# Recurrent branch of a hybrid layer: three slots for each channel tile, VectorE's steps one and two slots behind ScalarE's

## What was changed

Each channel tile of the recurrence gets three slots instead of two or three. VectorE's step one comes one slot behind ScalarE's gates and step two two slots behind; before, they came in the same slot and one behind. VectorE convolves tile 0 ahead of the panels and each later tile behind step one of the tile before it, where all four came ahead before. A semaphore `conv_ready`, declared beside the others, counts the convolutions; `lru_in` counts finished tiles alone. The rotations, in slots 9 to 11 before, are in slots 10 and 11, and in a slot VectorE does them ahead of its recurrent steps.

```diff
--- before.py
+++ after.py
@@ -49,8 +49,8 @@
 NEG = -1.0e30
 
 
-LRU_SLOTS = (0, 2, 5, 7)
-ROTATE_SLOTS = {9: (0,), 10: (1, 2), 11: (3, 4)}
+LRU_SLOTS = (0, 3, 6, 9)
+ROTATE_SLOTS = {10: (0, 1), 11: (2, 3, 4)}
 VALUE_SLOT = 12
 SCORE_SLOT = 12
 Y_SLOT = 15
...
@@ -540,7 +540,7 @@
             def lru_gates(c):
                 if c == 0:
                     pe.wait_ge(in_lru, 16)
-                pe.wait_ge(lru_in, c + 1)
+                pe.wait_ge(conv_ready, c + 1)
                 if c:
                     pe.wait_ge(lru_gate, 4 * c)
                 for u in range(4):
@@ -897,7 +897,7 @@
                 if n:
                     act.wait_ge(ring_out, turn0 * RING + early_free(i))
                 if n == 19:
-                    act.wait_ge(lru_in, CT)
+                    act.wait_ge(conv_ready, CT)
                 if n == 11:
                     act.wait_ge(lru_mm, 4 * CT)
                 f(early_hi(n), ring[:, slot], ACT.Copy).then_inc(early_split_hi, 1)
@@ -943,7 +943,7 @@
 
             def lru(c):
                 if c:
-                    act.wait_ge(lru_in, CT + c)
+                    act.wait_ge(lru_in, c)
                 for u in range(4):
                     act.wait_ge(lru_mm, 4 * c + u + 1)
                     d = u // 2
@@ -981,8 +981,8 @@
             def weave_mixers(slot):
                 if slot in LRU_SLOTS:
                     lru(LRU_SLOTS.index(slot))
-                if slot - 1 in LRU_SLOTS:
-                    lru_scale(LRU_SLOTS.index(slot - 1))
+                if slot - 2 in LRU_SLOTS:
+                    lru_scale(LRU_SLOTS.index(slot - 2))
                 if slot == Y_SLOT:
                     act.wait_ge(nar_dve, START + 3)
                     act.wait_ge(nar_act, START + 3)
@@ -1267,17 +1267,18 @@
             dve.wait_ge(kv_dve, 4)
             dve.wait_ge(kv_act, 4)
 
-            for c in range(CT):
+            def lru_conv(c):
                 x, y = kvx[:, 4 + c, :, :], xc[:, c, :].rearrange("p (s t) -> p s t", s=2)
                 w = lambda j: par_("lru_w", 4 * j + c, 4 * j + c + 1)
                 step.done(dve.tensor_scalar(y, x, w(2), par_("lru_b", c, c + 1), ALU.mult, ALU.add))
                 step.done(dve.scalar_tensor_tensor(out=y[:, :, 2:T], in0=x[:, :, 0:T - 2], scalar=w(0), in1=y[:, :, 2:T], op0=ALU.mult, op1=ALU.add))
                 step.done(dve.scalar_tensor_tensor(out=y[:, :, 1:T], in0=x[:, :, 0:T - 1], scalar=w(1), in1=y[:, :, 1:T], op0=ALU.mult, op1=ALU.add))
-                dve.scalar_tensor_tensor(out=y[:, :, 0:T - 1], in0=x[:, :, 1:T], scalar=w(3), in1=y[:, :, 0:T - 1], op0=ALU.mult, op1=ALU.add).then_inc(lru_in, 1)
+                dve.scalar_tensor_tensor(out=y[:, :, 0:T - 1], in0=x[:, :, 1:T], scalar=w(3), in1=y[:, :, 0:T - 1], op0=ALU.mult, op1=ALU.add).then_inc(conv_ready, 1)
+
+            lru_conv(0)
 
             def lru(c):
-                if c == 0:
-                    dve.wait_ge(lru_in, CT)
+                dve.wait_ge(conv_ready, c + 1)
                 for d in range(2):
                     dve.wait_ge(lru_exp, 2 * c + d + 1)
                     dve.tensor_tensor(lB[d], lB[d], xc[:, c, :], ALU.mult)
@@ -1298,7 +1299,7 @@
                             step.done(dve.tensor_tensor_scan(o_, a_, b_, 0.0 if s == 0 else lT[1][:, 0:1], ALU.mult, ALU.add))
 
                 dve.tensor_tensor(xc[:, c, 0:T], lT[0][:, T:2 * T], lT[1][:, T:2 * T], ALU.add).then_inc(lru_in, 1)
-                dve.wait_ge(lru_in, CT + c + 1)
+                dve.wait_ge(lru_in, c + 1)
 
 
             def rotate(u):
@@ -1349,12 +1350,15 @@
             def weave_mixers(slot):
                 if slot % 5 == 0:
                     ada_add(A_NAR - 1 + slot // 5)
-                if slot in LRU_SLOTS:
-                    lru(LRU_SLOTS.index(slot))
-                if slot - 1 in LRU_SLOTS:
-                    lru_scan(LRU_SLOTS.index(slot - 1))
                 for u in ROTATE_SLOTS.get(slot, ()):
                     rotate(u)
+                if slot - 2 in LRU_SLOTS:
+                    lru_scan(LRU_SLOTS.index(slot - 2))
+                if slot - 1 in LRU_SLOTS:
+                    c = LRU_SLOTS.index(slot - 1)
+                    lru(c)
+                    if c + 1 < CT:
+                        lru_conv(c + 1)
                 if slot == VALUE_SLOT:
                     dve.wait_ge(vt_mm, 1)
                     dve.tensor_copy(v_tok.rearrange("p k c -> p (k c)"), PS[:, 4:6, :].rearrange("p a b -> p (a b)")).then_inc(vt_copied, 1)
```

More of the change, by code:

```diff
@@ L259, in build @@
             kv_dve kv_act nar_dve nar_act
-            lam_exp lam_ready lru_in lru_mm lru_gate lru_tanh lru_exp lru_var lru_root gelu_ready
+            lam_exp lam_ready conv_ready lru_in lru_mm lru_gate lru_tanh lru_exp lru_var lru_root gelu_ready
             rot_mm rot_used vt_mm vt_copied
@@ L275, in build @@
          kv_dve, kv_act, nar_dve, nar_act,
-         lam_exp, lam_ready, lru_in, lru_mm, lru_gate, lru_tanh, lru_exp, lru_var, lru_root, gelu_ready,
+         lam_exp, lam_ready, conv_ready, lru_in, lru_mm, lru_gate, lru_tanh, lru_exp, lru_var, lru_root, gelu_ready,
          rot_mm, rot_used, vt_mm, vt_copied,
```

## The computation

```python
pl = hl @ w_in                                  # latent: k, v, recurrent input, q, hyena, y, gates
q_l = apply_rope(q_l, cos, sin); k_l = apply_rope(k_l, cos, sin)
o_att = latent_attention(q_l, k_l, v_l, k_c, v_c, attn_sink)
xc = dwconv(xr, lru_conv_w, lru_conv_b)         # width 4, context and latent
# rg_lru_bidir, for each direction d:
r = sigmoid(blockdiag(xc, wa[d]) + ba[d])
i = sigmoid(blockdiag(xc, wx[d]) + bx[d])
log_a = -8 * r * softplus(-lam[d])
b = sqrt(-expm1(2 * log_a)) * (i * xc)
h = linear_scan(exp(log_a), b, h0, reverse)     # h0 from the context tokens
o_lru = gelu(y_l) * (h_forward + h_backward)
# then merge_branches, residual, mixture of experts, final norm
```

## Where the time went without the edit

| | |
|---|---|
| time, median of 3 runs | 1529.4 us (1528.8 to 1530.59) |
| profiled execution: its own time, its span | 1532.69 us, 1530.9 us |
| TensorE busy (matmul) | 1408.1 us, 92% |
| VectorE busy | 694.4 us, 45% |
| ScalarE busy | 402.2 us, 26% |
| chain that ended last, by engine | PE 76%, DMA 10%, DVE 9%, ACT 3% |

### Its profile

The page is one execution under the profiler, slowest core; times in us unless marked ns, Lnnn a source line. Parts: engine busy times, 40 slices in busy tenths (PEclk is TensorE's granted clock), DMA queues, the critical chain, the costliest instruction groups (busy, mean ns, idle before and its releaser), DMA issues.

```text
span 1530.9 us, 22358 instructions
## 1 busy us (share of the span) xinstructions
PE 1408.1 (92%) x9060; PEld 1007.2 (66%) x9060; DVE 694.4 (45%) x1157; ACT 402.2 (26%) x419; POOL 0.2 (0%) x4
## 2 busy tenths in 40 slices
PE   4788998889999999999999989959999998999986
PEld 1226776778887889999989989935444443444433
DVE  1746328675666554334443356573322322312315
ACT  0114227635443233333333333330000000000001
POOL 0000000000000000000000000000000000000000
PEclk7889999999999999999999999979999999999998
DMA  9995436455555358577576687516999999999992
GB/s 370 421 371 210 191 121 253 153 217 220 221 220 220 112 194 307 185 275 274 186 306 232 241 343 281 182 38 249 421 421 421 421 421 419 422 421 421 421 421 118
DMA packets 59565, 434.16 MB, mean 284 GB/s; under 512 B 6624, under 2 KB 6688, under 8 KB 7456
## 3 DMA queue, kind: packets, MB, share of 16 engines
q1 hardware_dynamic: 58176, 421.55, 69.6%
q10 hardware_dynamic: 1312, 11.50, 1.9%
HBM read 430.93 MB, written 2.10 MB: 283 GB/s over the span
## 4 chain that ended last, share of the span: by engine, by line
PE 76%; DMA 10%; DVE 9%; ACT 3%; issue 2%; SPq 0%; ACTq 0%; DVEq 0%
PE ps L391 75%; DMA ring<-w_exp 6%; DMA norm_x<-ctx_t 2%; DMA lru_m<-w_exp 2%; DVE norm_x L1160 1%; DVE ring_r L1210 1%; PE ps L411 1%; DVE kvx L1657 1%; ACT arena L951 0%; PE ps L581 0%; DVE kvx L1681 0%; DVE arena L1298 0%; DVE arena L1286 0%; DVE arena L1283 0%; DVE arena L1292 0%
## 5 line engine op out<-in xcount | busy, mean ns | idle before, releaser
L391 PE MATMUL ps<-norm_x_r,ring_r 128*128 128x256 f32 x1408 | 406.9, 289 | 17.5 <-DVE proj L1393 14.4
L391 PE MATMUL ps<-norm_x_r,arena_r 128*128 128x256 f32 (+1 forms) x1472 | 305.5, 288 | 0.0
L391 PEld LDWEIGHTS ps<-norm_x_r,ring_r 128*128 128x128 f32 x1408 | 272.7, 194 | 24.9 <-DVE proj L1393 16.1
L1440 DVE TENSOR_TENSOR ring_r<-ring,arena_r 128x2048 fp32r<-128x2048 f32 x68 | 155.8, 2293 | 228.7 <-ACT arena_r L1021 194.5
L391 PEld LDWEIGHTS ps<-norm_x_r,arena_r 128*128 128x128 f32 x1472 | 241.6, 192 | 2.5
L1021 ACT ACTIVATE arena_r<-ring 128x2048 fp32r<-128x2048 f32 x54 | 103.1, 1912 | 173.8 <-PE ps L391 173.8
L391 PE MATMUL ps<-ring,arena 128*64 128x512 f32 x512 | 116.0, 597 | 6.7 <-ACT arena L1100 5.3
L391 PE MATMUL ps<-arena_r,proj_r 128*128 128x256 f32 (+1 forms) x576 | 108.9, 297 | 4.8 <-DVE kvx L1657 4.8
L391 PE MATMUL ps<-ring,silu_c 128*32 128x512 f32 x768 | 92.2, 618 | 20.3 <-DMA ring<-w_ada 11.0
L391 PEld LDWEIGHTS ps<-arena_r,proj_r 128*128 128x128 f32 x576 | 86.3, 193 | 27.2 <-issue 19.5
L391 PE MATMUL ps<-proj_r,ring_r 128*128 128x256 f32 (+1 forms) x256 | 81.3, 317 | 6.3 <-DVE ring_r L1210 4.5
(11 more groups left out here) (273 smaller groups left out, 1948.1 us busy)
## 6 DMA issues: line engine op xcount, KB each, us to landing
ring<-w_exp SPq DMA_DIRECT2D x128, 1024.0 KB, 21.3
ring<-w_ada SPq DMA_DIRECT2D x96, 1024.0 KB, 9.3
ring<-w_in SPq DMA_DIRECT2D x80, 1024.0 KB, 5.0
norm_x<-w_exp SPq DMA_DIRECT2D x32, 1024.0 KB, 19.7
ring<-w_br SPq DMA_DIRECT2D x16, 1024.0 KB, 4.8
ring<-w_out SPq DMA_DIRECT2D x16, 1024.0 KB, 6.9
con<-w_exp SPq DMA_DIRECT2D x16, 1024.0 KB, 20.4
lru_m<-w_exp SPq DMA_DIRECT2D x16, 1024.0 KB, 22.3
```

What stands on the lines that cost most here:

```text
L391: return pe.matmul(o, l, r, start=start, stop=stop, **kw)
L1440: dve.tensor_tensor(ring_r[:, slot], ring[:, slot], w_hi[i % 2], ALU.subtract).then_inc(split_lo, 1)
```

## Expected

TensorE was taken to set the pace where the change acts, except at two waits for the narrow panel's evacuation on VectorE. Sum: 1529.4 - 4 + 5.6 + 1.5 + 1.5 = 1534 us, range 1529.5 to 1538.0.

## Measured

The kernel needs nearly the same time, 0.22% more.

The changed kernel takes 1533.44 us (median, 1532.84 to 1535.2) against 1530.53 us for the kernel before, timed beside it: a ratio of 1.0022, 95% interval 1.0012 to 1.0031. It is slower by about 3 us. The profiled execution has a span of 1533.4 us, against 1530.9 us.

What follows compares the result with a forecast made beforehand.

Steps and rivals of the forecast that it cites:

- The first panel: At the first panel's evacuation wait: TensorE goes on at about 268.5 us instead of 272.1, 3.6 us saved.
- The second panel: At the second panel's evacuation: it lands at 310.2 us instead of 314.2, 4 us ahead in all, TensorE's idle about unchanged.
- The wait at rotation 4: Among the third panel's rotations: TensorE at 328 us waits until VectorE reads rotation 2 at about 334, 5.6 us lost.
- The first row maximum: After the rotations: VectorE reaches the first row maximum at about 347 us, costing 1 to 2 us more.
- The clock: Behind the new idle at rotation 4: a possible half-clock stretch, up to 2.7 us more, counted by half and more.
- room made for tile 0: VectorE's convolution block drops from 11.3 us to 2.8 at a time, letting tile 0 go early as TensorE's gates allow.
- The other side: At the rotations: ScalarE finishes tile 3's gates earlier, the wait is short, 4 us stay, time 1526; faster given 0.10.

## Looking back

### Why the prediction of slower was right, and which terms were off

**The main cause.** The change has three parts: the slots with VectorE's lag, the spread convolutions and the later rotations. The loss is made by the spread convolutions. With all four convolutions put back ahead of the panels and all else of the change kept, the kernel took 1526.44 us, 4.9 below the kernel before, where the changed kernel is 2.9 above. So this part costs 7.8 us in the changed kernel, and the result would be a gain without it. This is three convolutions of 2.8 us, less about 0.5. The reason shows in VectorE's order of time. Before, the last three of the four convolutions (8.5 of 11.3 us) ran while TensorE and ScalarE worked on tile 0's gates. In the changed kernel VectorE is idle there (2.0 and 5.8 us) and does each later convolution (2.8 us) between step one and step two of a tile. The next tile's gates on ScalarE wait for step two, ScalarE's high half of the next weights stands behind those gates and VectorE's low half needs the high half, and so VectorE arrives at the rotations late. Spread alone in the kernel before, the same convolutions made it 4.9 us slower, by 2.9 and 2.8 us at the two evacuation waits.

**The first panel: right.** The prediction had TensorE go on 3.6 us earlier, behind a wait for ScalarE's evacuation in place of VectorE's. It was 3.8 us, from a wait of 8.9 before to 5.1 after.

**The second panel: right up to the third panel's start, then too small.** It had TensorE 4 us ahead at the start of the third panel, because step one, convolution and step two of tile 2 stand in a row and the evacuation follows. It was 4.3 us ahead there (309.22 us, 75.2 behind tile 0's gates, where the kernel before has 79.5). The wait was another one than predicted. TensorE was to be idle for about as long as before; it was idle for 3.5 us in place of 5.5, for tile 3's convolution and not for the evacuation. The lower clock then fell on the gates of tile 3 (6.39 us in place of 3.6) while VectorE was not yet done with the evacuation (308.61 us). So all but about 0.6 us of it cost nothing, and the panel's first chunk ran at full clock but for its start, where before it had not (6.2 us in place of 8.3). Behind that chunk TensorE was 6.4 us ahead; the prediction has no term for this.

**The wait at rotation 4: right, under-sized.** Rotation 4 waits until VectorE has read rotation 2, and step one of tile 3 (4.1 us) and two weight splits (2.36 each) are ahead of that. 5.6 us were predicted, 6.9 measured. Both ends came about 2 to 3 us earlier than placed: TensorE was there at 325.2 us and not at 328, and rotation 2 was read at 331.9 and not at 334.

**The first row maximum: missed.** A further 1 to 2 us were put on TensorE waiting for VectorE's first row maximum. There is no such wait in the changed kernel. VectorE reached this row maximum at 344.5 us and not at 347 as placed. The first probabilities were ready at 347.3 us and TensorE came to them at 349.0. That margin of 1.6 us is less than the 2.2 us that TensorE lost at the lower clock behind the rotation, so at full clock it might have waited. With rotations 2 and 3 in two further banks, and so no wait at rotation 4, TensorE did wait 1.1 us for the first probabilities.

**The clock: right, but larger.** 1.5 us were put on the fall behind rotation 4's wait. A rotation and a chunk behind the wait took 8.77 us where they take about 6.6 at full clock: 2.2. Two terms were left out: the 0.9 us of a rotation that had run in TensorE's idle time before the third panel, and the two earlier stretches at the lower clock, which changed length as well. All in all the clock cost 2.4 us more than before.

**The sum, and where the loss was laid.** Its sum was a loss of 4.6 us; 2.9 us were measured by the medians and 3.5 in the traces. That the predicted time of 1534.0 us lies only 0.6 from the measured 1533.4 is in part luck: the kernel before took 1530.5 us beside the result and not 1529.4, and the terms' errors cancel in part (2.4 us too little gained by the second panel, 1.5 for a wait that did not come, against 1.3, 0.7 and 0.9 us of loss too little). It held a loss of more than 0.2% most likely; the measured 0.22%, with an interval of 0.12 to 0.31%, does not settle on which side of 0.2% it lies. The prediction laid the loss to the rotations and the steps of tile 3 around them. That wait is where it shows and not where it comes from. With it taken away by two more banks the changed kernel took 1532.0 us, a gain of about 2 us where the wait and its clock had made 9; with the convolutions ahead it stayed, at 7.5 us, and the kernel gained 7.8. The prediction saw the spread convolutions as room made for tile 0, whose step one cannot begin before ScalarE's gates are done (242.5 us), so the room was worth nothing. Step one of tile 0 even begins later, 12.6 us behind the start of the gates in place of 10.8 (246.61 and 245.58 us), as a weight split that waits for ScalarE is now ahead of it.

**The other side.** The way to a faster kernel was given as an early end of tile 3's gates on ScalarE, which would keep the gain. Those gates ended at 314.6 us; the prediction's own times put them at about 316 (step two of tile 2 ends at 309.5 and the gates take 6.5). That is 1.4 us earlier, but TensorE came to rotation 4 about 3 us earlier too, and the wait was longer and not shorter. The later rotations alone, in the kernel before, cost 3.3 us: a second and real term, which the slots' gain more than covers when the convolutions are ahead. How much the slots gain without the later rotations was not run.

The Trainium skill, page "Perfetto Trace Analysis", section "Optimization Strategies", advises to optimize the engines that block the critical path when the matmul engine is idle waiting for them. The trace agrees only if "block" is followed past the wait itself: the engine named at rotation 4 was VectorE, and it had itself been idle for 25.4 us in four waits for ScalarE between 238 and 317 us.

### What to carry to other kernels

Work that depends on nothing later belongs in the idle time ahead of a chain, even as a block: three convolutions, 8.5 us together, cost about 0.5 us there, and 2.8 us each between two steps of the chain. Before a wait is taken for the cause, ask whether the releasing engine is late for the next steps too: if it is, another buffer only moves the wait, here 6.9 us into 5.2 and 1.1. When a change has three parts, its total says nothing about each, as here a gain and two losses made 0.2%.

### What the runs showed of the hardware

TensorE's granted clock fell behind some waits and not behind others. After 3.49 us of waiting the eight passes of a tile's gates took 6.39 us in place of 3.6, and after 6.88 us a pair of passes took 2.04 in place of 1.02. The granted clock of 332.10 to 333.90 us, in that pair, was 0.50, the level of 1.2 GHz. After 3.79 us, with more banks for the rotations, the gates took 5.40. After 1.20 us (convolutions ahead) and 1.81 us (later rotations alone) no fall shows. After 2.78 us, with the convolutions ahead, the chunk behind took 5.8 us, as at full clock, and the granted clock of 255 to 270 us was 1.00, against 0.82 in the changed kernel (the busy times of five engines in that stretch, then the clock, the DMA share and GB/s; the changed kernel first):

```profile
255.00:270.00 15.00, 9.86 (x55) 4.99 (x54) 6.68 (x9) 10.68 (x14) 0.00 (x0) 0.82 0.81 306
...
255.00:270.00 15.00, 12.22 (x84) 7.34 (x83) 6.71 (x10) 13.16 (x15) 0.00 (x0) 1.00 0.82 311
```

So shortening the first wait from 5.1 to 2.8 us went with 2.4 us less of waiting and 1.7 us less of low clock, in these two executions (the same chunk took 7.5 us in the changed kernel). What a fall costs varies from one execution to another. The second panel's first chunk, 5.8 us at full clock, took 7.35 us in the kernel before and 8.50 with the later rotations alone, behind the same wait of 8.9 us. It took 7.28 behind the longest wait, 11.8 us. So a microsecond of clock in one trace is not a property of the change alone. The Trainium skill, page "TensorE: Matmul & The Clock Gate", section "What's actually happening", says that the gate has two states, 1.2 and 2.4 GHz, and the durations here agree.

A tile's gates make ScalarE load tables three times, ahead of sigmoid, exp and square root. Each load took 1.28 us in the trace. Where the input was ready, the next instruction began at once: the load at 239.87 us was over when exp began at 241.16 us. The Trainium skill, page "ScalarE: Activation LUTs", section "What ACT_TABLE_LOAD costs", gives about 1283 ns for the load, which agrees, and a further drain of about 1380 ns for each switch; between tanh's end, the load and exp no such time shows here, and the measurement decides.
